# Last projection of a decoder block: more chunks in seven products, and half a low part by an accumulating transfer

### What does this kernel compute?

```python
    hf = rmsnorm(x, norm_ffn[l])
    act = jax.nn.silu(hf @ w_gate[l]) * (hf @ w_up[l])
    x = x + jnp.einsum('bsf,fd->bsd', act, w_down[l])   # (256 x 5632) @ (5632 x 2048)
return rmsnorm(x, norm_final)
```

### Which lines change?

`DOWN_S` goes from six to eight chunks in each half, every second one from 3 to 17. In the plain chunks between them (6, 8, ..., 16) VectorE makes only the first half of the low part. For the second half ScalarE writes the negated high part to `w_lo`, and a transfer issued by GpSimd adds the weights to it from memory (512 KB each, 12 in all). TensorE takes the products of units 2 and 3 last there and waits for the transfer before them. The staged tiles of the activations get three slots in place of two and are staged one chunk earlier. `t_hi` waits for the high products of the chunk of seven before and no longer for its low ones.

```diff
-DOWN_S = (3, 6, 9, 12, 15, 18)
+DOWN_S = (3, 5, 7, 9, 11, 13, 15, 17)
...
-        a_hi, a_lo = at("a_hi", [P, 2, 2, SEQ], F32R, LATE_F), at("a_lo", [P, 2, 2, SEQ], F32R, LATE_F + AT)
+        a_slot_of = [(at(f"a_hi{b}", [P, 2, SEQ], F32R, hi), at(f"a_lo{b}", [P, 2, SEQ], F32R, lo))
+                     for b, (hi, lo) in enumerate(((LATE_F, LATE_F + AT), (LATE_F + 2048, LATE_F + AT + 2048),
+                                                   (R1 + 4096, R1 + 6144)))]
...
+        ADDED = [g * DN + s for g in range(2) for s in (6, 8, 10, 12, 14, 16)]
...
 # SyncE, load of a chunk
                 sp.wait_ge(lo_split, chunk.count(1 - RAW_SLOTS))
+                if is_added(c - RAW_SLOTS):
+                    sp.wait_ge(lo_negated, ADDED.index(c - RAW_SLOTS) + 1)
...
 # GpSimd
+            def low_added(c):
+
+                k, col = c % DN * 2, c // DN * 2 * COLS
+                pool.wait_ge(lo_negated, ADDED.index(c) + 1)
+                nc.gpsimd.dma_start(w_lo[:, down_chunk(c).split, CH // 8:], w_down_k[:, k + 1, col:col + 2 * COLS],
+                                    accum_op=ALU.add).then_inc(lo_added, 16)
+
-            for d in range(ND):
-                down_forms(d)
+            down_forms(0)
+            for c in range(1, 2 * DN):
+                if c + 2 in DOWN_S[1:]:
+                    down_forms(DOWN_S.index(c + 2))
+                if is_added(c):
+                    low_added(c)
...
 # ScalarE
             def stage(c):
                 if c >= 2:
-                    act.wait_ge(lo_used, down_chunk(c).count(-1))
+                    act.wait_ge(lo_used, down_chunk(c).count(-2))
...
                     act.wait_ge(t_step, turns * T_STEPS + T_STEPS)
-                    act.wait_ge(lo_used, s_chunk_before(c).count(1))
+                    act.wait_ge(hi_used, s_chunk_before(c).count(1))
+                    act.wait_ge(t_lo_done, turns)
                     copy(t_hi[:], t_raw[:].rearrange("p u n -> p (u n)")).then_inc(t_hi_done, 1)
                 split(chunk)
-                stage(c)
+                if is_added(c):
+                    act.wait_ge(lo_used, chunk.count(1 - SPLIT_SLOTS))
+                    copy(w_lo[:, chunk.split, CH // 8:], w_raw[:, chunk.raw, CH // 8:], scale=-1.0).then_inc(lo_negated, 1)
+                if c + 1 < 2 * DN:
+                    stage(c + 1)
...
 # VectorE
             def down_split(c):
 
-                stage(c)
+                if c == 1:
+                    stage(1)
...
                     dve.wait_ge(t_hi_done, down_turns(c) + 1)
+                    dve.wait_ge(lo_used, s_chunk_before(c).count(1))
                     V.tensor_tensor(t_lo[:], t_raw[:].rearrange("p u n -> p (u n)"), t_hi[:].bitcast(F32),
                                     ALU.subtract).then_inc(t_lo_done, 1)
-                split(down_chunk(c))
+                chunk = down_chunk(c)
+                if is_added(c):
+                    dve.wait_ge(hi_split, chunk.count(1))
+                    dve.wait_ge(lo_used, chunk.count(1 - SPLIT_SLOTS))
+                    V.tensor_tensor(w_lo[:, chunk.split, 0:CH // 8], w_raw[:, chunk.raw, 0:CH // 8],
+                                    w_hi[:, chunk.split, 0:CH // 8].bitcast(F32), ALU.subtract).then_inc(lo_split, 1)
+                else:
+                    split(chunk)
+                if c + 1 < 2 * DN:
+                    stage(c + 1)
...
 # TensorE
                 pe.wait_ge(lo_split, chunk.count(1))
+                if is_added(c):
+                    parts = sorted(parts, key=lambda part: part[2] in (2, 3))
                 for n, part in enumerate(parts):
                     name = part[0]
+                    if is_added(c) and n == 4:
+                        pe.wait_ge(lo_added, 16 * (ADDED.index(c) + 1))
```

More of the change, by code:

```diff
@@ L298, in hybrid_block, with down_forms_of @@
         form_raw1 = at("form_raw1", [P, 12, P], F32, LATE)
-        a_hi, a_lo = at("a_hi", [P, 2, 2, SEQ], F32R, LATE_F), at("a_lo", [P, 2, 2, SEQ], F32R, LATE_F + AT)
+        a_slot_of = [(at(f"a_hi{b}", [P, 2, SEQ], F32R, hi), at(f"a_lo{b}", [P, 2, SEQ], F32R, lo))
+                     for b, (hi, lo) in enumerate(((LATE_F, LATE_F + AT), (LATE_F + 2048, LATE_F + AT + 2048),
+                                                   (R1 + 4096, R1 + 6144)))]
         ND = len(DOWN_S)
-        down_form_hi = at("down_form_hi", [P, 4 * ND, P], F32R, LATE_F + 4096)
-        down_form_lo = at("down_form_lo", [P, 4 * ND, P], F32R, LATE_F + AT + 4096)
+        ND_MAIN = min(ND, 6)
+        down_form_hi = at("down_form_hi", [P, 4 * ND_MAIN, P], F32R, LATE_F + 4096)
+        down_form_lo = at("down_form_lo", [P, 4 * ND_MAIN, P], F32R, LATE_F + AT + 4096)
+        down_more = [at(n, [P, 8, P], F32R, R1 + 8192 + 4096 * k) for k, n in enumerate(["down_more_hi", "down_more_lo"])]
+        def down_forms_of(part, d):
+            if d < ND_MAIN:
+                return (down_form_hi, down_form_lo)[part][:, 4 * d:4 * d + 4, :]
+            return down_more[part][:, 4 * (d - ND_MAIN):4 * (d - ND_MAIN) + 4, :]
         down_form_raw = at("down_form_raw", [P, 2, 4, P], F32, R1)
-        assert 4 * ND * P * 4 <= AT - 4096
+        assert 4 * ND_MAIN * P * 4 <= AT - 4096 and ND <= ND_MAIN + 2
         g_final = at("g_final", [P, D], F32, LATE)
@@ L383, in hybrid_block @@
         extra_out = sem("extra_out")
+        lo_negated, lo_added = sem("lo_negated"), sem("lo_added")
         x_picked, x_form_step, x_form_hi_done, x_form_lo_done = (sem("x_picked"), sem("x_form_step"),
@@ L434, in down_chunk, with is_added @@
             return Chunk(G_DOWN + c)
+        ADDED = [g * DN + s for g in range(2) for s in (6, 8, 10, 12, 14, 16)]
+        def is_added(c):
+            return c in ADDED
         def is_down_s(c):
@@ L1085, in stage @@
                 if c >= 2:
-                    act.wait_ge(lo_used, down_chunk(c).count(-1))
+                    act.wait_ge(lo_used, down_chunk(c).count(-2))
                 k = c % DN * 2
-                copy(a_hi[:, c % 2], actT[:, k:k + 2, :]).then_inc(a_hi_staged, 1)
+                copy(a_slot_of[c % 3][0][:], actT[:, k:k + 2, :]).then_inc(a_hi_staged, 1)
             def down_split(c):
@@ L1097, in down_split @@
                         act.wait_ge(down_form_step, 3 * (d + 1))
-                        copy(down_form_hi[:, 4 * d:4 * d + 4, :], down_form_raw[:, d % 2]).then_inc(
-                            down_form_hi_done, 1)
+                        copy(down_forms_of(0, d), down_form_raw[:, d % 2]).then_inc(down_form_hi_done, 1)
                     act.wait_ge(t_step, turns * T_STEPS + T_STEPS)
-                    act.wait_ge(lo_used, s_chunk_before(c).count(1))
+                    act.wait_ge(hi_used, s_chunk_before(c).count(1))
+                    act.wait_ge(t_lo_done, turns)
                     copy(t_hi[:], t_raw[:].rearrange("p u n -> p (u n)")).then_inc(t_hi_done, 1)
                 split(chunk)
-                stage(c)
+                if is_added(c):
[3 more added lines that the diff above has]
+                    stage(c + 1)
             def squares(r, n, at_sum):
@@ L1803, in stage @@
                 if c >= 2:
-                    dve.wait_ge(lo_used, down_chunk(c).count(-1))
+                    dve.wait_ge(lo_used, down_chunk(c).count(-2))
                 k = c % DN * 2
-                V.tensor_tensor(a_lo[:, c % 2], actT[:, k:k + 2, :], a_hi[:, c % 2].bitcast(F32),
-                                ALU.subtract).then_inc(a_lo_staged, 1)
+                hi, lo = a_slot_of[c % 3]
+                V.tensor_tensor(lo[:], actT[:, k:k + 2, :], hi[:].bitcast(F32), ALU.subtract).then_inc(a_lo_staged, 1)
             def down_split(c):
-                stage(c)
+                if c == 1:
+                    stage(1)
                 if is_down_s(c):
@@ L1815, in down_split @@
                         dve.wait_ge(down_form_hi_done, d + 1)
-                        V.tensor_tensor(down_form_lo[:, 4 * d:4 * d + 4, :], down_form_raw[:, d % 2],
-                                        down_form_hi[:, 4 * d:4 * d + 4, :].bitcast(F32),
+                        V.tensor_tensor(down_forms_of(1, d), down_form_raw[:, d % 2], down_forms_of(0, d).bitcast(F32),
                                         ALU.subtract).then_inc(down_form_lo_done, 1)
                     dve.wait_ge(t_hi_done, down_turns(c) + 1)
+                    dve.wait_ge(lo_used, s_chunk_before(c).count(1))
                     V.tensor_tensor(t_lo[:], t_raw[:].rearrange("p u n -> p (u n)"), t_hi[:].bitcast(F32),
                                     ALU.subtract).then_inc(t_lo_done, 1)
-                split(down_chunk(c))
+                chunk = down_chunk(c)
[8 more added lines that the diff above has]
+                    stage(c + 1)
             block_of = lambda t, r, n: t[:, r, n * COLS:(n + 1) * COLS]
@@ L2384, in tile @@
                         r = int(name[1]) - 1
-                        return (a_hi, a_lo)[part][:, c % 2, int(name[2]) - 1, r * P:(r + 1) * P]
```

(5 more changed lines are left out.)

### What does the profiler show before the change?

The page is one execution under the profiler, slowest core; times in us unless marked ns, Lnnn a source line. Parts: engine busy times, 40 slices in busy tenths (PEclk is TensorE's granted clock), DMA queues, the critical chain, the costliest instruction groups (busy, mean ns, idle before and its releaser), DMA issues.

```text
span 1685.1 us, 19963 instructions
## 1 busy us (share of the span) xinstructions
PE 1672.5 (99%) x7509; PEld 1382.2 (82%) x7509; DVE 1460.9 (87%) x1291; ACT 925.2 (55%) x800; POOL 69.7 (4%) x67
## 2 busy tenths in 40 slices
PE   9999999999999999999999999999999999999997
PEld 7888888888888888888888888888888888888886
DVE  6999657589999999988987499999999999898887
ACT  6656444455545555555544466565656555655554
POOL 1000311000000000000000000000000000230000
PEclk9999999999999999999999999999999999999999
DMA  9456565556576655656655555656665666566653
GB/s 376 154 202 213 181 190 179 189 188 236 200 220 233 215 200 200 202 197 200 200 184 216 181 193 200 200 200 200 200 200 201 202 201 203 188 205 218 224 193 107
DMA packets 124497, 340.89 MB, mean 202 GB/s; under 512 B 7436, under 2 KB 7564, under 8 KB 123784
## 3 DMA queue, kind: packets, MB, share of 16 engines
q1 hardware_dynamic: 122592, 334.68, 59.1%
q10 hardware_dynamic: 1832, 5.22, 1.0%
HBM read 333.60 MB, written 2.10 MB: 199 GB/s over the span
## 4 chain that ended last, share of the span: by engine, by line
PE 93%; DVE 3%; issue 1%; DMA 1%; ACT 1%; ACTq 0%; POOL 0%; POOLq 0%; DVEq 0%; SPq 0%
PE ps L2017 13%; PE ps L2008 13%; PE ps L2009 13%; PE ps L2313 9%; PE ps L2315 9%; PE ps L2319 8%; PE ps L2397 4%; PE ps L2396 4%; PE ps L2401 4%; PE ps L1931 4%; PE ps L1932 4%; PE ps L1940 4%; DVE w_lo L1169 1%; PE ps L2038 1%; PE ps L2039 1%
## 5 line engine op out<-in xcount | busy, mean ns | idle before, releaser
L1169 DVE TENSOR_TENSOR w_lo<-w_raw,w_hi 128x2048 fp32r<-128x2048 f32 x307 | 707.2, 2305 | 81.5 <-ACT w_hi L675 80.7
L675 ACT ACTIVATE w_hi<-w_raw 128x2048 fp32r<-128x2048 f32 (+1 forms) x311 | 588.2, 1896 | 342.8 <-PE ps L2009 118.7
L2008 PE MATMUL ps<-w_hi,xT_hi 128*128 128x512 f32 x540 | 210.7, 390 | 0.0
L2009 PE MATMUL ps<-w_hi,xT_lo 128*128 128x512 f32 x540 | 210.2, 389 | 0.0
L675 ACT ACTIVATE t_hi<-t_raw 128x1536 fp32r<-128x1536 f32 x55 | 81.9, 1489 | 128.1 <-PE ps L2319 87.1
L2017 PE MATMUL ps<-w_lo,xT_hi 128*128 128x512 f32 x540 | 144.5, 390 | 0.2 <-DVE w_lo L1169 0.2
L2313 PE MATMUL ps<-w_hi,fT_hi 128*128 128x512 f32 x356 | 140.8, 396 | 0.8 <-DVE w_lo L1169 0.8
L2315 PE MATMUL ps<-w_hi,fT_lo 128*128 128x512 f32 x356 | 138.9, 390 | 0.0
L2017 PEld LDWEIGHTS ps<-w_lo,xT_hi 128*128 128x128 f32 x540 | 101.2, 188 | 22.1 <-DVE w_lo L1169 1.2
L2008 PEld LDWEIGHTS ps<-w_hi,xT_hi 128*128 128x128 f32 x540 | 101.5, 188 | 21.5 <-issue 0.4
L2009 PEld LDWEIGHTS ps<-w_hi,xT_lo 128*128 128x128 f32 x540 | 101.4, 188 | 21.0
(11 more groups left out here) (459 smaller groups left out, 3167.9 us busy)
## 6 DMA issues: line engine op xcount, KB each, us to landing
w_raw<-in_w_in SPq DMA_DIRECT2D x126, 1024.0 KB, 4.9
w_raw<-in_w_gate SPq DMA_DIRECT2D x88, 512.0 KB, 3.7
w_raw<-in_w_up SPq DMA_DIRECT2D x88, 512.0 KB, 4.5
w_raw<-in_w_down SPq DMA_DIRECT2D x44, 1024.0 KB, 5.2
w_raw<-in_w_branch_b SPq DMA_DIRECT2D x16, 1024.0 KB, 5.0
w_raw<-in_w_branch_a SPq DMA_DIRECT2D x16, 1024.0 KB, 5.1
w_raw<-in_w_out SPq DMA_DIRECT2D x16, 1024.0 KB, 5.1
late<-nat ACTq DMA_DIRECT2D x6, 448.0 KB
```

The source lines that it names most:

```text
L675: copy = lambda o, i, **kw: nc.scalar.activation(o, i, ACT.Copy, **kw)
L1169: V.tensor_tensor(w_lo[:, chunk.split, :], w_raw[:, chunk.raw, :], w_hi[:, chunk.split, :].bitcast(F32), ALU.subtract).then_inc(lo_split, 1)
L2008: T.matmul(ps[:, banks[name], :], tile(0, t), moving(0, u), start=begins, stop=False)
L2009: last = T.matmul(ps[:, banks[name], :], tile(1, t), moving(0, u), start=False, stop=False)
```

### How fast was the old version?

| what | us |
|---|---|
| median of 3 runs | 1687.25 (1686.5 to 1688.8) |
| the profiled execution's own time | 1686.9 |
| its span in the profile | 1685.1 |
| TensorE matmul busy | 1672.5 (99%) |
| VectorE busy | 1460.9 (87%) |
| ScalarE busy | 925.2 (55%) |
| GpSimd busy | 69.7 (4%) |
| TensorE in the chain that ended last | 93% |

### Did it help?

New time over old: 1.0047, so close to no change.

| | median us | lowest to highest |
|---|---|---|
| before | 1686.50 | 1685.72 to 1688.80 (7 runs) |
| changed | 1695.09 | 1691.86 to 1699.46 (7 runs) |

The changed kernel takes 1.0047 times as long, 95% interval 1.0037 to 1.0057: 8.6 us slower. Its runs also spread over 7.6 us, those of the kernel before over 3.1 us. The profiled execution, with 1692.41 us among the fastest, has a span of 1690.8 us, so the trace shows 5.7 us of the loss.

What follows compares the result with a forecast made beforehand. The prediction took TensorE, busy for all 30.00 us from 1490 to 1520 us, as the bound. Likeliest was 1687.25 - 2.7 (matmuls saved) + 1 (waiting) = 1685.5 us, range 1683.5 to 1712 us.

Steps and rivals of the forecast that it cites:

- What TensorE saves: Last projection, TensorE always busy: four more chunks go from eight products to seven, so 12 matmuls of 0.224 us leave, 2.7 us.
- VectorE just fits: Per pair of chunks VectorE needs 9.3 us, 10.0 us in the first half, against TensorE's 10.1; about 1 us waiting.
- The room for the transfer: Accumulating transfer can start about 1 us into the seven-product chunk and is needed 41 products of 0.224 us on: 8.2 us.
- The step that failed: A plain transfer of twice the bytes lands 5.2 us after issue, so half of it, even slowed, should fit.
- The way to slower that the prediction named: Transfer rereads and rewrites its target beside loads, taking 10.2 us; TensorE waits 2 us at each of 12 chunks: 1708.5 us.

### Why was the prediction wrong?

The main cause: TensorE waits for the accumulating transfer, 10.0 us in eight of twelve chunks of the profiled run, against 2.7 us of matmuls saved. With the transfers left out and all else kept, the kernel took 1684.82 us, against 1695.09 us with them and about 1686.6 us before the change.

- What TensorE saves: forecast 12 matmuls, 2.7 us. The direction is shown by the kernel without transfers, 1.85 us faster than before. In the changed kernel the waits for the transfers cover it.
- VectorE just fits, with about 1 us of waiting: this held roughly. It is busy for 29.79 of 30 us from 1490 to 1520 us, in the first half, and in the kernel without transfers TensorE waits 1.8 us for its low parts. With VectorE making all low parts the kernel took 1690.25 us, so the help was needed.
- The room for the transfer, 8.2 us from its issue to the products that need it: too large by 0.8 us. The prediction let the issue come 1 us behind the moment the chunk's slot of `w_lo` becomes free (the first weight load of the chunk of seven products ahead of it, right behind the last product that used the slot). In the profiled run the issue came 1.8 to 1.9 us behind it, in the first of the twelve rounds 2.5 us: some 0.4 us until ScalarE began, 1.04 to 1.07 us of copying where 0.96 was estimated, 0.3 to 0.4 us until the issue. From there to the first product that needs the transfer lie 41 others, 9.3 us in the trace (chunks of 24 products follow each other every 5.44 us, 0.227 us a product), so 7.4 us were left, 6.8 us in the first round. Landing less room gives the wait of each of the twelve rounds to within 0.1 us, and no wait where it is negative.
- The step that failed: that a plain transfer of twice the bytes lands 5.2 us after its issue, so that half of it, even slowed, should fit. This took the price of an accumulating transfer from a plain one. It landed after 8.0 us (up to 9.6), against a room of 7.4 us. With the same transfer overwriting and not adding, the landing was 5.8 us and the kernel took 1685.16 us: about 2.2 us of the landing go with the adding, which nearly doubles the share of the DMA engines' time (13.7% against 7.1%). With the adding kept and the plain loads halved beside it, it landed after 7.2 us and the kernel took 1686.97 us: at least 0.8 us come from sharing the engines with the loads.
- Both misses counted. In a room of 8.2 us the median landing of 8.0 us would still have fitted, and the same twelve landings would have kept TensorE waiting for 3.8 us in place of 10.0, by an estimate from the twelve landings of the trace.
- The way to slower that the prediction named, a transfer slowed by reading and writing back its target beside the loads, is the one that came, at a smaller size: it allowed 10.2 us, a landing that no measurement had given, and 2 us of waiting at each of 12 chunks (1708.5 us); measured were 8.0 us and 10.0 us over eight chunks. The range reached to 1712 us because of it and held the time, and slower by over 0.2% had been given a chance of 0.44. The forecast that the time falls by a little, to 1685.5 us, did not hold.

The Trainium skill bears on both parts of the landing. Its page "DMA: Bandwidth & Descriptors", section "Rules for kernel authors", says that an accumulate reads its destination and writes it later. The trace agrees as far as nearly doubled engine time for equal bytes can show it (13.7% against 7.1%). The same page of the Trainium skill, section "Issuing engines are not separate DMA queues", says that transfers issued by different engines run on the same 16 DMA engines and interleave. The trace agrees, since the adding transfer landed after 7.2 us in place of 8.0 when the loads that SyncE issues were halved. The same page of the Trainium skill, section "Anatomy of one DMA — SWDGE (gpsimd) path", fits a transfer issued by GpSimd as 2.0 us plus bytes over 436 GB/s, which by an estimate is 3.2 us for 512 KB. The plain one measured here took 5.8 us at the median (3.8 at best) beside the loads, and the adding one 8.0, and the measurement decides.

What stays open: why single runs of the changed kernel differ by 7.6 us. With the transfers left out the runs lie within 2.0 us and with plain transfers within 0.9 us, so it comes with the adding beside the full loads, but only one run was traced. Nor is it shown why three of the adding transfers, the last ones, landed after 5.6 to 5.9 us and so in time, when the nine before them took 7.1 to 9.6 us. The trace shows that most of those nine moved their first packet 1.4 to 3.5 us later than the last ones did, while loads held the DMA engines, but no run moved the issue against the loads. Whether another moment of issue, an earlier start or a smaller part by transfer would keep the 1.85 us was not tried.

### What carries over to other kernels?

A transfer that adds into its target must be priced as one: here it took nearly twice the DMA engines' time of a plain transfer of the same bytes and landed 2.2 us later. Before handing work to a DMA, count the whole ring from the slot that comes free to the product that needs it (the writing engine's start, its copy, the issue, the landing), from a trace where there is one: 0.8 us left out before the issue made the room 8.2 us on paper and 7.4 us on the chip. Compare the room with the longest landing, since each late one stops the engine that sets the pace. Where an engine is full throughout a stage, a small saving on it (2.7 us here) is soon less than the waits of a late helper (10.0 us).

### What was not expected of the hardware?

The issue of the adding transfer kept GpSimd busy for 0.886 us, that of the same transfer without the adding for 0.569 us.

One of VectorE's operations, the sum of 128x512 elements into `w_raw`, has a median of 693 ns in the changed kernel but goes up to 1769 ns. The long ones lie beside GpSimd's sums of activations (`down_form_raw`), which now follow the issues in GpSimd's program, and not beside the issues themselves:

```profile
1517.58 1.03 POOL L677 TENSOR_TENSOR down_form_raw<-actT 128x256 f32<-128x256 f32 x1
1517.40 1.77 DVE L1282 TENSOR_TENSOR w_raw<-t_raw,w_raw 128x512 f32<-128x512 f32 x1
...
1646.89 0.88 POOL L690 DMA_DIRECT2D w_lo<-in_w_down  x1 [9.36 <-ACT w_lo L706]
1647.04 0.69 DVE L1282 TENSOR_TENSOR w_raw<-t_raw,w_raw 128x512 f32<-128x512 f32 x1
```

The five of 16 that overlap such a sum of GpSimd took 836 to 1769 ns; of the eleven others none took over 693 ns, the one that lies wholly within an issue (from 1647.04 us) 691 ns. With the transfers left out all 16 take 691 to 694 ns, and there GpSimd's sums fall beside another operation of VectorE, the sum of 128x1024 elements, which six times took 1478 to 1482 ns and otherwise 1215 to 1221 ns. On the time this did not show: in the changed kernel TensorE waited for VectorE only once, for 0.2 us.
